# Score products of paired heads: three passes over 96 rows against two over 128 rows and a shared pass over 32

## The diff under test

The 288 rows of a score product (three times 96) are laid out anew. Buffers `qT[HI]` with `kT[LO]` hold one matmul over 128 rows: plain high query with plain low key, and rotary high and rotary low query with the rotary high key. `qT[LO]` with `kT[HI]` hold another: plain high and plain low query with two copies of the plain high key. The 32 rows that are left, rotary high query with rotary low key, lie apart: for an even tile on rows 32 to 63, for the next odd tile on rows 0 to 31 (`apart`, `rope_low`), and are issued for two tiles one after the other, into the banks of both, ahead of the even tile. So the even tile also waits for the odd tile's bank. The copies are written by added or longer instructions of ScalarE and GpSimd, and three steps of `ORDER` move.

```diff
-    ("out", 3), ("turn", 0, 3), ("norm", 1, 1), ("score", 2, 0), ("weigh", 0, 2), ("out", 4), ("norm", 1, 2),
-    ("weigh", 0, 3), ("split_kv",), ("exp", 1, 3), ("exp", 2, 0), ("rope", 1, 1), ("norm", 1, 3), ("out", 5),
-    ("out", 6), ("score", 2, 1), ("fold", 0), ...
+    ("out", 3), ("turn", 0, 3), ("norm", 1, 1), ("weigh", 0, 2), ("out", 4), ("norm", 1, 2),
+    ("weigh", 0, 3), ("split_kv",), ("exp", 1, 3), ("rope", 1, 1), ("norm", 1, 3), ("out", 5),
+    ("score", 2, 0), ("out", 6), ("score", 2, 1), ("exp", 2, 0), ("fold", 0), ...
...
@@ GpSimd, "rope" @@
-                        pool.tensor_tensor(qT[LO][rows, hd, b, :], rope[b][rows, 0, :], qT[HI][rows, hd, b, :],
+                        even = qT[HI][rows, hd, b, :].rearrange("p (n two t) -> p n two t", two=2, t=P)[:, :, 0]
+                        zero = ident[rows, 0:1].rearrange("p (n t) -> p n t", n=1).to_broadcast([B_ROPE, 2, P])
+                        pool.tensor_tensor(apart[B_ROPE:2 * B_ROPE, 2 * hd + b].rearrange("p (n t) -> p n t", t=P), even, zero,
+                                           ALU.add)
+                        pool.tensor_tensor(qT[HI][B_QK:P, hd, b, :], rope[b][rows, 0, :], qT[HI][rows, hd, b, :],
                                            ALU.subtract).then_inc(rope_split, 1)
...
@@ ScalarE, "k_up", "q_up", "rope" @@
-                        for hd in range(2):
-                            ins = act.activation(kT[HI][0:B_NOPE, hd, s[1], :],
-                                                 ps[hd * B_NOPE:(hd + 1) * B_NOPE, :], ACT.Copy)
+                        for rows in (slice(0, B_NOPE), slice(B_NOPE, 2 * B_NOPE)):
+                            for hd in range(2):
+                                ins = act.activation(kT[HI][rows, hd, s[1], :],
+                                                     ps[hd * B_NOPE:(hd + 1) * B_NOPE, :], ACT.Copy)
...
-                        act.activation(qT[HI][0:B_NOPE, hd, b, :], ps[0:B_NOPE, :], ACT.Copy,
-                                       scale=B_SCALE).then_inc(q_hi, 1)
+                        twice = ps[0:B_NOPE, :].rearrange("p (o t) -> p o t", o=1).to_broadcast([B_NOPE, 2, S])
+                        act.activation(q_both[0:B_NOPE, :, hd, b, :], twice, ACT.Copy, scale=B_SCALE).then_inc(q_hi, 1)
...
-                        act.activation(qT[HI][B_NOPE:B_QK, hd, b, :], rope[b][B_NOPE:B_QK, 0, :],
+                        act.activation(qT[HI][B_NOPE:B_QK, hd, b, :], rope[b][B_NOPE:B_QK, 0, :], ACT.Copy)
+                        odd = rope[b][B_NOPE:B_QK, 0, :].rearrange("p (n two t) -> p n two t", two=2, t=P)[:, :, 1]
+                        act.activation(apart[0:B_ROPE, 2 * hd + b].rearrange("p (n t) -> p n t", t=P), odd,
                                        ACT.Copy).then_inc(rope_hi, 1)
...
@@ TensorE, "score" @@
-                        for m, (a, z) in enumerate(SPLIT_PRODUCT):
-                            if t == 0 and z == LO:
-                                _, k_slot, k_used = ring(p, ("k_up", b))
-                                pe.wait_ge(ring_taken[k_slot], k_used + 1)
-                            if t == 0 and a == LO:
-                                _, q_slot, q_used = ring(p, ("q_up", hd, b))
-                                pe.wait_ge(ring_taken[q_slot], q_used + 1)
-                            ins = pe.matmul(ps[:, :], qT[a][0:B_QK, hd, b, t * P:(t + 1) * P], kT[z][0:B_QK, hd, b, :],
-                                            start=(m == 0), stop=(m == 2))
-                        ins.then_inc(ring_done, 1)
+                        tile = slice(t * P, (t + 1) * P)
+                        if t % 2 == 0:
+
+                            _, odd_slot, odd_used = ring(p, ("score", u, t + 1))
+                            if not (first and odd_used == 0):
+                                pe.wait_ge(ring_taken[odd_slot], odd_used)
+                            part = slice(t // 2 * P, (t // 2 + 1) * P)
+                            for group, bank in enumerate((ring_ps[odd_slot], ps)):
+                                rows = slice(group * B_ROPE, (group + 1) * B_ROPE)
+                                pe.matmul(bank[:, :], apart[rows, 2 * hd + b, part], rope_low[rows, b, :],
+                                          start=True, stop=False)
+                        if t == 0:
+                            _, k_slot, k_used = ring(p, ("k_up", b))
+                            pe.wait_ge(ring_taken[k_slot], k_used + 1)
+                        pe.matmul(ps[:, :], qT[HI][:, hd, b, tile], kT[LO][:, hd, b, :], start=False, stop=False)
+                        if t == 0:
+                            _, q_slot, q_used = ring(p, ("q_up", hd, b))
+                            pe.wait_ge(ring_taken[q_slot], q_used + 1)
+                        pe.matmul(ps[:, :], qT[LO][:, hd, b, tile], kT[HI][:, hd, b, :], start=False,
+                                  stop=True).then_inc(ring_done, 1)
```

More of the change, by code:

```diff
@@ L1263, in stage_b_in @@
         early, rope_parts, rope_sum = keep["rope_table"], keep["rope_parts"], keep["rope_sum"]
+        rope_low = keep["rope_low"]
         rope, table = early[:, 0:2 * S].rearrange("p (a t) -> p a t", a=2), early[:, 2 * S:3 * S]
@@ L1466, in _ @@
                 act.wait_ge(turned, n + 1)
-                for par in range(2):
-                    ins = act.activation(kT[HI][B_NOPE:B_QK, par, b, :], turn_ps[n % 4][B_NOPE:B_QK, :], ACT.Copy)
+                for rows in (slice(B_NOPE, B_QK), slice(B_QK, P)):
+                    for par in range(2):
+                        ins = act.activation(kT[LO][rows, par, b, :], turn_ps[n % 4][B_NOPE:B_QK, :], ACT.Copy)
                 ins.then_inc(turn_hi, 1)
@@ L1585, in _ @@
                 dve.wait_ge(turn_hi, n + 1)
-                for par in range(2):
-                    ins = dve.tensor_tensor(kT[LO][B_NOPE:B_QK, par, b, :], turn_ps[n % 4][B_NOPE:B_QK, :],
-                                            kT[HI][B_NOPE:B_QK, par, b, :], ALU.subtract)
+                for group in range(2):
+                    low = rope_low[group * B_ROPE:(group + 1) * B_ROPE, b, :]
+                    ins = dve.tensor_tensor(low, turn_ps[n % 4][B_NOPE:B_QK, :],
+                                            kT[LO][B_NOPE:B_QK, 0, b, :], ALU.subtract)
                 ins.then_inc(turn_taken, 1)
@@ L1713 @@
     ("v_turn", 1), ("weigh", 0, 0), ("score", 1, 3), ("y", -1), ("turn", 0, 2), ("exp", 1, 2), ("weigh", 0, 1),
-    ("out", 3), ("turn", 0, 3), ("norm", 1, 1), ("score", 2, 0), ("weigh", 0, 2), ("out", 4), ("norm", 1, 2),
-    ("weigh", 0, 3), ("split_kv",), ("exp", 1, 3), ("exp", 2, 0), ("rope", 1, 1), ("norm", 1, 3), ("out", 5),
-    ("out", 6), ("score", 2, 1), ("fold", 0), ("score", 2, 2), ("turn", 1, 0), ("turn", 1, 1), ("score", 2, 3),
+    ("out", 3), ("turn", 0, 3), ("norm", 1, 1), ("weigh", 0, 2), ("out", 4), ("norm", 1, 2),
+    ("weigh", 0, 3), ("split_kv",), ("exp", 1, 3), ("rope", 1, 1), ("norm", 1, 3), ("out", 5),
+    ("score", 2, 0), ("out", 6), ("score", 2, 1), ("exp", 2, 0), ("fold", 0), ("score", 2, 2), ("turn", 1, 0), ("turn", 1, 1), ("score", 2, 3),
     ("norm", 2, 0), ("exp", 2, 1), ("out", 7), ("exp", 2, 2), ("out", 8), ("norm", 2, 1), ("weigh", 1, 0),
@@ L1819, in sem @@
             return ctx.enter_context(nc.semaphore(name))
-        qT = [sb(f"qT{s}", [P, 2, NB, S], F32R) for s in "hl"]
+        q_both = sb("qT", [P, 2, 2, NB, S], F32R)
+        qT = [q_both[:, n] for n in (HI, LO)]
         v = sb("v", [P, NB, QT, 2, 2 * B_V], F32R)
@@ L1830, in stage_b_heads @@
         table = rope_table[:, 2 * S:3 * S]
+        rope_at = -(-nc.sbuf_base // 32) * 32
         rope = [rope_table[:, 0:2 * S].rearrange("p (a t) -> p a t", a=2), sb("rope", [P, 2, S])]
+        rope_low = keep["rope_low"]
+        apart = nc.alloc_sbuf_tensor_at("apart", [P, 2 * NB, 2 * P], F32R, offset=rope_at)
         raw_q, raw_kv, raw_o = keep["raw_q"], keep["raw_kv"], sb("raw_o", [P, HALF])
@@ L2114, in body @@
                         dve.wait_ge(q_hi, N + 1)
-                        dve.scalar_tensor_tensor(qT[LO][0:B_NOPE, hd, b, :], ps[0:B_NOPE, :], B_SCALE,
+                        dve.scalar_tensor_tensor(qT[LO][B_NOPE:2 * B_NOPE, hd, b, :], ps[0:B_NOPE, :], B_SCALE,
                                                  qT[HI][0:B_NOPE, hd, b, :], ALU.mult,
@@ L2339, in sb @@
                 return inner.enter_context(nc.sbuf_tensor(name, shape, dt))
+            table_at = -(-nc.sbuf_base // 32) * 32
             keep = {
+                "rope_table": sb("rope_table", [P, 3 * S], F32),
                 "cT": [[sb(f"c{n}T{s}", [P, kt, NB * S], F32R) for s in "hl"] for n, kt in (("q", KQ), ("kv", KKV))],
@@ L2348, in build @@
                 "rope_sum": inner.enter_context(nc.semaphore("rope_sum")),
-                "rope_table": sb("rope_table", [P, 3 * S], F32),
                 "raw_kv": sb("raw_kv", [P, KKV * 2 * P], F32),
@@ L2352, in build @@
             }
```

(1 more changed line is left out.)

## What the kernel has to compute

```python
def blockwise_attention(q, k, v):
    B, S, H, dq = q.shape            # dq = 64 + 32
    scale = dq ** -0.5
    ...
        s = jnp.einsum('bqhd,bkhd->bhqk', qblk, k).astype(jnp.float32) * scale
        p = jax.nn.softmax(s, axis=-1).astype(v.dtype)
        return jnp.einsum('bhqk,bkhd->bqhd', p, v)

def mla_mixer(h, w_in, q_norm_g, w_q_up, kv_norm_g, w_kv_up, w_out):
    ...
    qf = jnp.concatenate([q[..., :B_NOPE], q_rope], axis=-1)
    kf = jnp.concatenate([kv[..., :B_NOPE], jnp.broadcast_to(k_rope, (B, S, B_HEADS, B_ROPE))], axis=-1)
    o = blockwise_attention(qf, kf, kv[..., B_NOPE:])
    y = o.reshape(B, S, B_BRANCH) * jax.nn.silu(gate)
    return y @ w_out
```

## Where the time went without the edit

| | before |
|---|---|
| median of three runs | 1701.97 us (1701.71 to 1702.21) |
| profiled execution, its own time | 1704.78 us |
| its span | 1703.0 us |
| PE / DVE / ACT / POOL busy over the span | 96% / 74% / 52% / 42% |
| 1420 to 1475 us: PE / DVE / ACT / POOL busy | 55.00 / 49.64 / 43.01 / 41.52 us |
| 1640 to 1703 us: PE / DVE / ACT / POOL busy | 45.23 / 55.60 / 37.50 / 26.74 us |
| score matmuls (L2246) | 3 x 128, 56.6 + 51.4 + 51.0 us |

### Profiler output for the unedited kernel

One profiled execution on the slowest core, in us unless ns is written; L12 is line 12 of the kernel. 1 busy time (PEld: TensorE's weight loads), 2 busy tenths in 40 slices (PEclk: granted clock), 3 DMA queues, 4 the chain that ended last, 5 costly groups with the idle time before them and its releaser, 6 DMA issues. The chain is left out here.

```text
span 1703.0 us, 26132 instructions
## 1 busy us (share of the span) xinstructions
PE 1633.4 (96%) x8288; PEld 1371.6 (81%) x8288; DVE 1255.8 (74%) x2057; ACT 885.1 (52%) x1927; POOL 723.1 (42%) x563
## 2 busy tenths in 40 slices
PE   4899999999999999999999999899989999999995
PEld 3688888888888888888888878698877888888884
DVE  7777686786786785876867841344987988888988
ACT  5346445454363363464453651233228777777775
POOL 5343343433333423433333431211317777777773
PEclk9899999999999999999999999999999999999998
DMA  4011111111111111111111350121001000000002
GB/s 160 32 51 59 47 63 50 44 61 49 55 62 48 44 62 55 62 49 40 61 53 56 108 202 1 39 81 69 1 1 50 18 10 28 28 28 28 6 7 117
DMA packets 39720, 88.76 MB, mean 52 GB/s; under 512 B 4592, under 2 KB 4720, under 8 KB 39408
## 3 DMA queue, kind: packets, MB, share of 16 engines
q1 hardware_dynamic: 39664, 88.04, 15.1%
HBM read 80.16 MB, written 7.86 MB: 52 GB/s over the span
## 5 line engine op out<-in xcount | busy, mean ns | idle before, releaser
L1089 PE MATMUL bankA<-hT_t,w_high 128*128 128x512 f32 x1280 | 404.2, 397 | 6.0 <-DVE part L859 6.0
L542 POOL TENSOR_TENSOR w_low<-w_low_raw,w_high 128x512 fp32r<-128x512 f32 x120 | 162.0, 1364 | 442.1 <-ACT w_high L621 442.1
L1089 PE MATMUL bankA<-hT_b,w_high 128*128 128x512 f32 x960 | 303.8, 398 | 9.7 <-DVE hT_b L785 8.5
L1089 PEld LDWEIGHTS bankA<-hT_t,w_high 128*128 128x128 f32 x1280 | 234.8, 189 | 51.9 <-issue 6.2
L1089 PE MATMUL bankA<-hT_t,w_low 128*128 128x512 f32 x640 | 250.4, 391 | 0.0
L859 DVE TENSOR_TENSOR part<-bankA,part 128x512 f32<-128x512 f32 x176 | 120.5, 684 | 124.6 <-PE bankA L1089 124.6
L1089 PEld LDWEIGHTS bankA<-hT_b,w_high 128*128 128x128 f32 x960 | 175.5, 189 | 44.9 <-DVE hT_b L785 6.0
L1089 PE MATMUL bankA<-hT_b,w_low 128*128 128x512 f32 x480 | 188.4, 392 | 0.0
L621 ACT ACTIVATE w_high<-w_low_raw 128x512 fp32r<-128x512 f32 x238 | 143.0, 624 | 58.8 <-PE bankA L1089 27.6
L558 POOL TENSOR_TENSOR qk<-part,qk 128x512 fp32r<-128x512 f32 x72 | 103.4, 1436 | 150.5 <-ACT qk L672 150.5
L1089 PEld LDWEIGHTS bankA<-hT_t,w_low 128*128 128x128 f32 x640 | 120.7, 189 | 26.2
(11 more groups left out here) (265 smaller groups left out, 3822.4 us busy)
## 6 DMA issues: line engine op xcount, KB each, us to landing
w_low_raw<-a_w_in SPq DMA_DIRECT2D x118, 256.0 KB, 2.8
w_late<-a_w_in SPq DMA_DIRECT2D x40, 256.0 KB, 2.6
X<-x_prompt SPq DMA_DIRECT2D x8, 512.0 KB, 6.6
X<-x_sample SPq DMA_DIRECT2D x8, 512.0 KB, 7.5
bias<-alibi SPq DMA_DIRECT2D x8, 512.0 KB, 3.9
gateT<-b_w_gate SPq DMA_DIRECT2D x8, 512.0 KB, 4.0
raw_o<-b_w_out SPq DMA_DIRECT2D x16, 256.0 KB, 2.7
y_heads<-gate SPq DMA_DIRECT2D x14, 256.0 KB, 2.0
```

Of the source, the lines that this page charges most:

```text
L542: pool.tensor_tensor(weight(LO, w), raw(w), weight(HI, w), ALU.subtract).then_inc(w_split[w], 1)
L1089: ins = pe.matmul(ps[:, :], weight(a, w)[:, k * P:(k + 1) * P], tokens(c, o, k), start=(fresh and i == 0), stop=(i == last), skip_group_ch ...
```

## A guess before measuring

TensorE, without idle time, was taken to bound the head stage. Running 64 couples side by side would save 14.7 us at best, less 6 us of changeovers, leaving 8 us: 1695 us, range 1685 to 1711.

## Timing with the edit

Run time went up by 2.9%.

The changed kernel takes 1751.34 us (median of four runs, 1751.32 to 1753.89) against 1702.09 us for the kernel before in the same session: a ratio of 1.0286, 95% interval 1.0274 to 1.0299. That is 49 us slower, where 1695 us was forecast. The span of the profiled execution is 1749.6 us.

The account below looks back on a forecast made before the run.

Parts of the forecast that it names:

- TensorE sets the pace in the head stage: Head stage: TensorE has no idle time in 55 us, so time saved in the matmul stream shortens the stage.
- New waits of TensorE of 1 us or less in all: Head stage: despite added ScalarE and GpSimd work and a longer rotary chain, TensorE gains waits of at most 1 us.
- The extra work: ScalarE, per pair of heads: added key, query and rotary copies, together 5.7 us, some 11 points of share, to about 90%.
- the sum: Score matmuls, 64 couples: 14.7 us saved at best, less 6 us for changes of the array's form, leaving 8 us.
- to cost 0.10 in changes of the array's form: Score matmuls: an estimated 0.05 us at each end of a couple for changing between full array and parts, 6 us in all.
- The strongest rival: Score matmuls: TensorE emptying costs 20.5 us against 14.7 saved, plus some 4 us of waits: about 1712 us; chance of slower 0.34.

## Afterwards

### Why the prediction was wrong

The main cause: the copies that the new layout needs are made by ScalarE and GpSimd right ahead of the score tiles, and TensorE now waits for them. With the added copies left out of seven of the eight pairs, and all else as changed, the kernel took 1732.88 us instead of 1751.34: 18.5 of the 49 us. Some 9.5 us more lie in the first pair: that much was left between a kernel that still made the added copies there and in the stage before, with the 32-row matmuls and the early demand for a bank gone (1716.28 us), and the old kernel with the moved steps alone (1706.78 us). No run left those copies out by themselves.

- **That TensorE sets the pace in the head stage was right, and it did not help.** Before, it had no idle time in a stretch of 55 us of the repeated pairs. After, it is idle for 2.6 us of 55, though ScalarE is busy only 81% and VectorE 82%.
- **"New waits of TensorE of 1 us or less in all" is the step that failed.** A couple is the two 32-row matmuls that are issued together for an even and an odd tile. At the couples TensorE now waits 28.4 us in all: 16.5 for GpSimd's part of the rotary query, 9.2 until VectorE has made a low part of the key, 2.7 for an exponential. Before, it waited 4.1 us at the score matmuls. The extra work was sized well: 5.7 us a pair for ScalarE was estimated, and 44.46 us in 55 against 43.01, over pairs of 55.81 and 51.23 us, make 5.1. But I judged it by shares of busy time. What counted was the room on one chain: before, GpSimd ended its part of the rotary query 1.11 us before TensorE came to the tile. Two more key copies of 0.59 us, a longer query copy, a rotary copy of 0.41 and a GpSimd addition of 0.60 went into that chain, and its end came 2.05 us later in the pair. The couple starts 0.06 us after the end of it and has waited 0.85 us. 3.8 us later another couple waits 1.26 us for the odd tile's bank, in which the second sequence's key lies until VectorE has read it, behind four key copies (2.39 us) instead of two. Leaving the copies out took 2.78 us off a pair of 55.81, and both waits were gone.
- **The first pair was not in the sum at all, nor was the stage before it.** From the last projection matmul to the first score it is 10.88 us where it was 4.51, and nothing else is left for TensorE to do there. Of the 6.37 us more, 2.68 are the longer chain of the first pair. The other 3.69 come from the stage before: its rotary key copies take ScalarE 4.33 us instead of 2.04, VectorE, which needs them, starts its row of gate tiles 2.05 us later and ends it 3.7 us later, and the head stage's first copy follows on that. Every trace with these copies shows this wait of TensorE as 10.5 us, every trace without them as 4.1. After it, the granted clock stays at half (0.50, the level of 1.2 GHz) longer: from 1285 to 1295 us it averages 0.63, where the kernel before had 1.00 (2.4 GHz).
- **The couple was forecast to save 0.23 us and to cost 0.10 in changes of the array's form; it costs more than it saves.** That the halves run side by side was right: with one of them left out, the next matmul still came after 0.43 us, and one execution took 1752.46 us. But a couple begins 0.32 us after the matmul before it, holds the next for 0.43, and the one after for 0.34, where the ordinary step is 0.23. Where the trace shows it between ordinary matmuls it takes 0.17 us more than two full ones. Putting full matmuls in its place took 0.93 us off a pair with the copies and 1.10 without, 0.12 to 0.14 a couple; over 64 couples 7 to 9 us lost where 8 us of gain stood in the sum. By the medians the couple was worth 5.3 and 13.0 us in these two comparisons, by the traces from the last projection matmul to the end 9.6 and 9.4.
- **The strongest rival had this mechanism, and too small a total.** It had TensorE empty itself twice a couple for 20.5 us against 14.7 saved (6 us lost) and 4 us of waits, 1712 us. The emptying was nearly right; the waits were several times that, 24 us more than before at the couples.
- **Asking for the odd tile's bank early and the moved steps were not priced.** With the copies and the couple gone, the kernel got 3.6 us faster without the early demand, nearly all of it in the last pair, where TensorE had waited 2.71 us for an exponential to free the bank. With the copies, the early demand has a part in the wait of 1.26 us in each pair as well: the odd tile's own matmuls come 1.90 us after that couple. The moved steps alone made the old kernel slower by 0.2% (1706.78 us, ratio 1.001 to 1.0029): 51.78 us a pair.

What stays open: how the wait for the bank is shared between the copies and the early demand, since no run has the copies without it, and what makes up the rest of the first pair's part, some 4 us of the 10.5 that the traces show, beside the longer wait of 6.4.

### What to carry to other kernels

When an engine has no gaps, ask of every instruction that a change adds elsewhere on which chain it stands, and how long before its use that chain ended so far: here there were 1.1 us of room, and shares of 78 to 90% said nothing of it. The stage ahead belongs to this too: four small copies there made the first score 3.7 us later. Packing small matmuls side by side pays only if what is packed at one change of form is worth more than the change: two 32-row matmuls at a time, 64 times among full matmuls, cost 0.12 to 0.14 us more than two full ones each time instead of saving 0.23. A buffer that is asked for one tile earlier has its own price, which shows where the schedule is tight: here 2.71 us in one place at the end, and a part of the waits wherever a longer chain holds the buffer.

### What the runs showed of the hardware

A 32-row matmul between full ones held up the next by 0.43 us whether one or two ran, and the weight load of that next one began only with the matmul itself (both at 1467.96 us in the changed kernel), while between full matmuls it begins a step ahead (at 1468.30 for the matmul at 1468.53). Going in took 0.09 us over the ordinary step of 0.23, coming out 0.11. The Trainium skill, "TensorE: Matmul & The Clock Gate", Part 3, gives 3.07 times the speed for four 32-row matmuls of 512 columns at once; no run here shows four, and two at a time did not pay with a change of form on either side.

GpSimd took 605 ns for 32 rows by 256 and 1277 ns for 32 by 512, and ScalarE 1013 ns for 64 rows by 1024 against 591 for 64 by 512: on ScalarE one longer instruction was cheaper than two, on GpSimd it was not, and either way it stood in the same chain.
